# Attention units with 1280 keys: the row maximum is taken in two parts instead of one

## The chip, the cores and the metric

The kernel runs on the 8 cores of one Trainium2 chip. Each core works on its own share of the tokens and none waits for another. The metric is the time of one execution in microseconds (us), that of the slowest core. A core has five engines that run side by side and wait for each other by semaphores: TensorE (PE in the profile, its weight loads PEld), VectorE (DVE), ScalarE (ACT), GpSimd (POOL) and SyncE (SP). Matrix products land in PSUM, here a tile `m_ps` of eight banks of 512 fp32 columns.

## The reference, cut to what matters

Two layers: an even one (SSM branch and differential attention side by side), and an odd one (Fourier mixing). The change lies in the attention of the even layer, which has 8 heads with two score maps each:

```python
s = jnp.einsum('bqhmd,bkhmd->bhmqk', qi.astype(F32), kf) * (DH ** -0.5)
p = jax.nn.softmax(s, axis=-1)
a = p[:, :, 0] - lam * p[:, :, 1]
return jnp.einsum('bhqk,bkhe->bqhe', a, vf)
```

The softmax subtracts the maximum of each row of scores ahead of the exponential. A query with context sees 1280 keys (256 cached and 1024 of its own), one without sees the 256 of its own sequence.

## The kernel before

A core has 1536 tokens, 12 tiles of 128 queries. The attention stage goes through 96 **units**: unit i is head h = i // 12 and query tile t = i % 12. Tiles 0 to 7 are **long** units (kind 0, 1280 keys), tiles 8 to 11 **short** ones (kind 1, 256 keys). Each unit has two maps, m = 0 and 1, so there are 128 long row maxima and 64 short ones.

Every engine has its own list of instructions, written out by hand in the order in which it takes them. For unit j:

- **PE** (`scores`, L530): the scores of map m into banks 3m to 3m+2, for a long unit three matmuls of 512, 512 and 256 columns; only the last of them signals ("S"). They may start when the exponential of the unit ahead has read the same banks. Between the two maps come the matmuls of an earlier unit: `a_t` (L546, L547: transpose and combine the two maps, 10 blocks of 128 keys in rounds of 4, 4 and 2) and `pv` (L562, times V).
- **DVE** (`mx`, L1378): one reduction over the 1280 columns, which writes minus the maximum to a column of `nmx` ("nm"). Between the maps comes `comb` of the unit ahead (L1385, L1387, L1392: three small instructions, each waiting for the one ahead of it, that make the diagonal matrix `dg` for `a_t`). So the row of a unit on DVE is: mx(j,0), comb(j-1), mx(j,1). In heads 1 to 7 the normalisation of the head before is put in: `var` (L1399, L1401) ahead of mx(3,0), `ob` (L1408, 1536 columns) behind mx(3,1), and `yb` (L1415) behind mx of tiles 5, 6 and 7.
- **ACT** (`exps`, L953): the exponential of one map over all 1280 columns with `nmx` as bias and the row sum as a second result. Its row for a unit is: exps(j,0), two small reads of the output of unit j-2 (L752, L972), exps(j,1), three copies of `a_t`'s result of unit j-1 out of PSUM (L752).

A wait is a semaphore value of the engine waited for. `wait_own` waits for the engine's own last instruction to be done; `up` adds one to the engine's semaphore and, with a label, makes that value known to others.

Of the kernel before, what the change touches and what calls it, by code (L numbers as in the profile page):

```python
# [83 lines left out]
class Kern:  # L84


    def __init__(self, nc, dr, es, table):
        self.nc, self.dr, self.table = nc, dr, table

        def sb(name, shape, dt):  # L90
            return es.enter_context(nc.sbuf_tensor("m_" + name, shape, dt))
# [179 lines left out]
def pe_program(q, e, K):  # L271
# [244 lines left out]
    def attn():  # L516
        def scores(i, m):
            h, t, kind = unit(i)
            Qt, Kt = K.Qt[h % 2][m], K.Kt[h % 2][m]
            take(3 * m, 3 * m + 1, 3 * m + 2)  # L520
            if t == 0:
                q.wait_ge("Q", h, m)
                q.wait_ge("K", h, m)
                q.wait_ge("Kc", h, m)
                if h < 2:
                    q.wait_ge("mask", h, m)
            qs = slice(t * 128, (t + 1) * 128)
            if kind == 0:
                for (c0, n) in ((0, 512), (512, 512), (1024, 256)):
                    mm = e.matmul(K.bank(3 * m, 3)[:, c0:c0 + n], lhsT=Qt[:, qs], rhs=Kt[:, c0:c0 + n], start=True, stop=True)  # L530
            else:
                c0 = 1280 + 256 * ((t - 8) // 2)
                mm = e.matmul(K.bank(3 * m)[:, 0:256], lhsT=Qt[:, qs], rhs=Kt[:, c0:c0 + 256], start=True, stop=True)
            mm.then_inc(*q.up("S", i, m))
            for b in range(3 * m, 3 * m + 3):
                frees[b] = [("ex", i, m)]

        def a_t(i, some):
            h, t, kind = unit(i)
            q.wait_ge("dg", i)  # L540
            for r, b, k0, n in rounds(kind)[some]:
                take(b)
                for k in range(n):
                    ks = slice((k0 + k) * 128, (k0 + k + 1) * 128)
                    po = K.bank(b)[:, k * 128:(k + 1) * 128]
                    e.matmul(po, lhsT=K.Pm[i % 2][0][:, ks], rhs=K.identb[:], start=True, stop=False)  # L546
                    mm = e.matmul(po, lhsT=K.Pm[i % 2][1][:, ks], rhs=K.dg[i % 2][:], start=False, stop=True)  # L547
                mm.then_inc(*q.up("AT", i, r))
                frees[b] = [("ATv", i, r)]

        def pv(i):
            h, t, kind = unit(i)
            if t == 0:
                q.wait_ge("V", h)
                q.wait_ge("Vc", h)
            take(6)
            po = K.bank(6)[:, 384:512]
            tiles = [10 + 2 * ((t - 8) // 2), 11 + 2 * ((t - 8) // 2)] if kind else range(10)
            for k, vt in enumerate(tiles):
                if k % 4 == 0:  # L560
                    q.wait_ge("ATv", i, k // 4)
                mm = e.matmul(po, lhsT=K.AT[i % 2][:, k, :], rhs=K.V[h % 2][:, vt, :], start=(k == 0), stop=(k == len(tiles) - 1))  # L562
            mm.then_inc(*q.up("pv", i))
            frees[6] = [("O", i)]

        def yb_t(h, r):
            q.wait_ge("ob", h)
            take(7)
            for k in range(4):
                mm = e.transpose(K.bankb(7)[:, k * 128:(k + 1) * 128], K.ob[:, 4 * r + k, :], K.identb[:])  # L570
            mm.then_inc(*q.up("ybT", h, r))
            frees[7] = [("yb", h, r)]

        scores(0, 0)
        scores(0, 1)
        for i in range(NU + 8):
            if i + 1 < NU:
                scores(i + 1, 0)
            if 1 <= i <= NU:
                a_t(i - 1, slice(0, 2))  # L580
            if i + 1 < NU:
                scores(i + 1, 1)
            if 1 <= i <= NU:
                a_t(i - 1, slice(2, 3))
                pv(i - 1)
            h, o = divmod(i, 12)
            if h >= 1 and 4 <= o <= 6:
# [507 lines left out]
def dve_program(q, e, K):  # L1095
# [275 lines left out]
    def attn():  # L1371
        def mx(i, m):
            kind = unit(i)[2]
            q.wait_ge("S", i, m)
            if i >= 2:
                q.wait_ge("ex", i - 2, m)
            c = 2 * (i % 2) + m
            e.reduce_max(out=K.nmx[:, c:c + 1], in_=K.bank(3 * m, 3)[:, 0:256 if kind else 1280], axis=AX.X, negate=True).then_inc(*q.up("nm", i, m))  # L1378

        def comb(i):  # L1380
# [743 lines left out]
```

## Time and profile before

| What | us |
|---|---|
| median of 3 runs | 1880.45 (1878.66 to 1882.74) |
| the profiled execution | 1884.77 |
| its span, slowest of 8 cores (core 5) | 1883.2 |
| spans of the cores | 1871.6 to 1883.2 |
| attention stage of core 5, first long maximum to last exponential | 737.3 to 1169.2 |
| DVE busy in the span / ACT / PE | 1067.5 / 803.0 / 1433.2 |

The span runs from the first to the last instruction of a core; the profiled execution adds 1.6 us around it. In a row of the timeline the columns are: start in us from the span's start, duration in us, engine, line of the kernel, operation, written tile <- read tiles, shapes, and in square brackets how long the engine had been idle and what ended that. A row of a group has busy us and mean ns of one instruction behind the first bar, and idle time ahead of them behind the second. Several instructions of one kind in a row are merged ("x3"), their duration then is that of all.

### The profile page before, as it was taken

How to read it: one execution, taken by the hardware profiler on the slowest of the kernel's cores; microseconds unless marked ns; L12 is line 12 of the kernel's file. 1: busy time of each engine (PE TensorE's matmuls, PEld its weight loads, DVE VectorE, ACT ScalarE, POOL GpSimd, SP SyncE). 2: the span in 40 equal slices, each digit the busy share in tenths (PEclk: the TensorE clock that was granted, in tenths of full speed). 3: DMA queues.
4: the chain of work that ended last, by engine and by line, in shares of the span. 5: the costliest groups of instructions: out<-in, count | busy, mean ns of one | idle time of the engine just before them, and what ended most of it. 6: DMA issues, size and time to landing. Idle time of an engine off the chain costs nothing.

```text
span 1883.2 us, 26608 instructions; the slowest of 8 cores (1871.6 to 1883.2 us)
## 1 busy us (share of the span) xinstructions
PE 1433.2 (76%) x8800; PEld 755.9 (40%) x8800; DVE 1067.5 (57%) x1784; ACT 803.0 (43%) x1580; POOL 89.7 (5%) x127
## 2 busy tenths in 40 slices
PE   0049998787899677676677665891899999999796
PEld 0034544333444543444444443340444444444342
DVE  0668886995487546667766666686123311111087
ACT  0533433332423764888878877132433311111021
POOL 0000000000210030000000000000000000000000
PEclk9989999888999998889978888895999999999898
DMA  8272427355993696602222121337111104123433
GB/s 143 92 164 68 107 98 161 108 168 146 279 204 121 181 227 126 117 20 56 60 51 60 37 55 24 101 112 170 23 23 23 23 24 68 25 42 68 89 123 123
DMA packets 89446, 184.11 MB, mean 98 GB/s; under 512 B 22872, under 2 KB 51416, under 8 KB 82656
## 3 DMA queue, kind: packets, MB, share of 16 engines
q0 software_dynamic: 23568, 61.82, 20.7%
q1 hardware_dynamic: 65744, 120.59, 20.3%
q8 instruction: 74, 1.21, 0.3%
q14 instruction: 60, 0.49, 0.1%
HBM read 181.92 MB, written 59.10 MB: 128 GB/s over the span
## 4 chain that ended last, share of the span: by engine, by line
PE 40%; DVE 23%; ACT 12%; issue 10%; DMA 9%; SPq 4%; DVEq 1%; ACTq 0%; POOL 0%; POOLq 0%
PE m_ps L712 9%; ACT m_X L953 5%; PE m_ps L627 4%; PE m_ps L701 4%; DVE m_X L1240 3%; PE m_ps L664 3%; PE m_ps L345 3%; ACT m_Y L752 3%; PE m_ps L530 3%; DVE m_stats L1099 2%; DMA m_H<-lk 2%; DVE m_q L1333 2%; DMA m_X<-xin 2%; PE m_ps L562 2%; SPq L1694 2%
## 5 line engine op out<-in xcount | busy, mean ns | idle before, releaser
L752 ACT ACTIVATE m_Y<-m_ps 128x512 bf16<-128x512 f32 (+6 forms) x411 | 230.5, 588 | 204.5 <-PE m_ps L627 59.3
L1378 DVE TENSOR_REDUCE m_nmx<-m_ps 128x1 f32<-128x1280 f32 (+1 forms) x192 | 217.0, 1131 | 62.1 <-PE m_ps L530 45.0
L953 ACT ACTIVATE m_X<-m_ps,m_nmx 128x1280 bf16<-128x1280 f32 (+1 forms) x192 | 199.3, 1038 | 16.2 <-DVE m_rz L1385 12.0
L712 PE MATMUL m_ps<-m_X,m_wr 128*128 128x512 bf16 x768 | 173.6, 379 | 2.4 <-DMA m_X<-m_U 2.4
L1240 DVE TENSOR_TENSOR m_X<-m_Y 128x1024 f32<-128x1024 f32 x128 | 151.1, 1222 | 19.3 <-DMA s_opQ<-m_X 12.7
L530 PE MATMUL m_ps<-m_X 128*128 128x512 bf16 (+1 forms) x384 | 109.6, 402 | 64.7 <-ACT m_X L953 62.2
L1511 DVE SCALAR_TENSOR_TENSOR m_Y<-m_ps,m_bfno,m_X 128x512 bf16<-128x512 f32 x48 | 36.0, 751 | 214.8 <-PE m_ps L712 214.8
L752 ACT ACTIVATE m_X<-m_ps 128x128 f32<-128x128 f32 (+4 forms) x184 | 73.0, 409 | 153.0 <-PE m_ps L471 50.6
L546 PE MATMUL m_ps<-m_identb,m_X 128*128 128x128 bf16 x704 | 106.2, 233 | 20.2 <-ACT m_junk L972 13.9
L1048 ACT ACTIVATE m_X<-m_ps 128x512 f32<-128x512 f32 x48 | 28.7, 597 | 216.7 <-PE m_ps L701 216.7
L712 PEld LDWEIGHTS m_ps<-m_X,m_wr 128*128 128x128 bf16 x768 | 75.1, 98 | 93.3 <-issue 2.9
L297 PE MATMUL m_ps<-m_wr,m_sc 128*2 128x512 bf16 x96 | 26.6, 434 | 110.2 <-DVE m_subg L1521 110.2
L547 PE MATMUL m_ps<-m_dg,m_X 128*128 128x128 bf16 x704 | 106.7, 234 | 0.0
L345 PE MATMUL m_ps<-m_H,m_wr 128*128 128x512 bf16 x384 | 100.7, 418 | 1.6 <-ACT m_H L772 1.6
L612 PE MATMUL m_ps<-m_wr,m_Y 128*128 128x512 bf16 x384 | 86.5, 389 | 13.0 <-DMA m_wr<-wout_o 11.9
L562 PE MATMUL m_ps<-m_X,m_Y 128*128 128x128 bf16 x704 | 59.4, 228 | 47.1 <-ACT m_Y L752 47.1
L546 PEld LDWEIGHTS m_ps<-m_identb,m_X 128*128 128x128 bf16 x704 | 73.0, 105 | 53.3 <-issue 46.7
L701 PE MATMUL m_ps<-m_H,m_wr 128*128 128x512 bf16 x384 | 90.7, 379 | 0.5 <-ACT m_U L752 0.5
L471 PE MATMUL m_ps<-m_wr,m_H 128*128 128x512 bf16 x384 | 88.5, 384 | 0.0
L483 PE MATMUL m_ps<-m_H,m_wr 128*128 128x512 bf16 x384 | 86.2, 388 | 2.9 <-ACT m_Y L933 2.9
L627 PE MATMUL m_ps<-m_H,m_wr 128*128 128x512 bf16 x384 | 85.7, 384 | 1.6 <-ACT m_H L772 1.6
L1141 DVE TENSOR_TENSOR m_X<-m_X 128x1024 bf16<-128x1024 f32 (+1 forms) x84 | 65.4, 795 | 30.0 <-DMA m_X<-lam_im 21.5
(197 smaller groups left out, 2310.7 us busy)
## 6 DMA issues: line engine op xcount, KB each, us to landing
m_wr<-wmod POOLq DMA_DIRECT2D x12, 1024.0 KB, 16.9
m_wr<-win_e POOLq DMA_DIRECT2D x12, 1024.0 KB, 15.9
m_X<-xin SPq DMA_DIRECT2D x24, 512.0 KB, 4.4
s_opW<-m_Y SPq DMA_DIRECT2D x16, 512.0 KB, 3.5
s_opQ<-m_X SPq DMA_DIRECT2D x32, 256.0 KB, 4.0
m_Y<-s_opW SPq DMA_DIRECT2D x16, 512.0 KB, 9.4
m_wr<-win_o POOLq DMA_DIRECT2D x8, 1024.0 KB, 16.4
m_wr<-wfno POOLq DMA_DIRECT2D x8, 1024.0 KB, 10.3
```

Of the source, the lines that this page charges most:

```text
L345: mm = e.matmul(K.bank(b), lhsT=wv[:, kt, (h % 4) * 128:(h % 4 + 1) * 128], rhs=K.hT[:, kt, tb * 512:(tb + 1) * 512], start=(kt == 0), sto ...
L530: mm = e.matmul(K.bank(3 * m, 3)[:, c0:c0 + n], lhsT=Qt[:, qs], rhs=Kt[:, c0:c0 + n], start=True, stop=True)
L546: e.matmul(po, lhsT=K.Pm[i % 2][0][:, ks], rhs=K.identb[:], start=True, stop=False)
L547: mm = e.matmul(po, lhsT=K.Pm[i % 2][1][:, ks], rhs=K.dg[i % 2][:], start=False, stop=True)
L562: mm = e.matmul(po, lhsT=K.AT[i % 2][:, k, :], rhs=K.V[h % 2][:, vt, :], start=(k == 0), stop=(k == len(tiles) - 1))
L627: mm = e.matmul(K.bank(b), lhsT=wv[:, kt, c0:c0 + 128], rhs=K.hT[:, kt, tb * 512:(tb + 1) * 512], start=(kt == 0), stop=(kt == 7))
L701: mm = e.matmul(K.bank(b), lhsT=wz[:, kt, (ot % 4) * 128:(ot % 4 + 1) * 128], rhs=K.hT[:, kt, ts], start=(kt == 0), stop=(kt == 7))
L712: mm = e.matmul(K.bank(b), lhsT=wf[:, kt, (ot % 2) * 128:(ot % 2 + 1) * 128], rhs=K.mixedT[:, kt, ts], start=(kt == 0), stop=(kt == 15))
L752: e.activation(out=out, in_=in_, func=AF.Copy, scale=scale).then_inc(*q.up(*label))
L953: e.activation(out=K.Pm[i % 2][m][:, 0:n], in_=K.bank(3 * m, 3)[:, 0:n], func=AF.Exp, bias=K.nmx[:, c:c + 1], scale=1.0, accum_out=K.Z[:, ...
L1240: e.tensor_tensor(out=t.rearrange("q (g k m) -> q g k m", k=16, m=16), in0=tab[:, gs, :].unsqueeze(3).to_broadcast([128, 4, 16, 16]), in1= ...
L1378: e.reduce_max(out=K.nmx[:, c:c + 1], in_=K.bank(3 * m, 3)[:, 0:256 if kind else 1280], axis=AX.X, negate=True).then_inc(*q.up("nm", i, m))
```

## The change

For long units the maximum is taken in three instructions. The first score matmul (columns 0 to 511) gets a signal of its own, "S0". DVE waits for S0 and reduces these 512 columns to a column of a new tile `nm2`; then it waits for S and reduces the other 768 columns to a second column; then it waits for its own two reductions and takes the smaller of the two columns (both are negated) into `nmx`, which signals "nm" as before. Short units stay as they were. The wait for the exponential of unit i-2 moves from ahead of the reduction to ahead of the last of the three.

```diff
+        self.nm2 = sb("nm2", [128, 4], F32)
...
                     mm = e.matmul(K.bank(3 * m, 3)[:, c0:c0 + n], lhsT=Qt[:, qs], rhs=Kt[:, c0:c0 + n], start=True, stop=True)
+                    if c0 == 0:
+                        mm.then_inc(*q.up("S0", i, m))
...
             kind = unit(i)[2]
+            c = 2 * (i % 2) + m
+            if kind == 0:
+                q.wait_ge("S0", i, m)
+                e.reduce_max(out=K.nm2[:, 2 * m:2 * m + 1], in_=K.bank(3 * m), axis=AX.X, negate=True).then_inc(*q.up())
+                q.wait_ge("S", i, m)
+                e.reduce_max(out=K.nm2[:, 2 * m + 1:2 * m + 2], in_=K.bank(3 * m, 3)[:, 512:1280], axis=AX.X, negate=True).then_inc(*q.up())
+                if i >= 2:
+                    q.wait_ge("ex", i - 2, m)
+                q.wait_own()
+                e.tensor_tensor(out=K.nmx[:, c:c + 1], in0=K.nm2[:, 2 * m:2 * m + 1], in1=K.nm2[:, 2 * m + 1:2 * m + 2], op=ALU.min).then_inc(*q.up("nm", i, m))
+                return
             q.wait_ge("S", i, m)
             if i >= 2:
                 q.wait_ge("ex", i - 2, m)
-            c = 2 * (i % 2) + m
             e.reduce_max(out=K.nmx[:, c:c + 1], in_=K.bank(3 * m, 3)[:, 0:256 if kind else 1280], axis=AX.X, negate=True).then_inc(*q.up("nm", i, m))
```

VectorE, tile 3 and the beginning of tile 4 of head 1, before (m_ps is PSUM, m_dg0 and m_dg1 the diagonal matrices of `comb`, m_rs the factors of `ob`; in brackets the semaphores that the instruction waits for):

```order
L1378 TENSOR_REDUCE m_nmx<-m_ps 128x1 [waits pe_done]
L1385 RECIPROCAL m_rz1<-m_Z 128x1 [waits act_done]
L1387 SCALAR_TENSOR_TENSOR m_cmb<-m_Z,m_nlam,m_rz1 128x1 [waits dve_done]
L1392 TENSOR_SCALAR m_dg0<-m_identb,m_cmb 128x128 [waits dve_done]
L1378 TENSOR_REDUCE m_nmx<-m_ps 128x1 [waits pe_done]
L1408 TENSOR_TENSOR m_Y<-m_X,m_rs 128x1536 [waits pool_done]
L1378 TENSOR_REDUCE m_nmx<-m_ps 128x1 [waits pe_done]
L1385 RECIPROCAL m_rz1<-m_Z 128x1 [waits act_done]
```

The same place now, from `comb` on (line numbers are those of the changed file):

```order
L1405 TENSOR_SCALAR m_dg0<-m_identb,m_cmb 128x128 [waits dve_done]
L1380 TENSOR_REDUCE m_nm2<-m_ps 128x1 [waits pe_done]
L1382 TENSOR_REDUCE m_nm2<-m_ps 128x1 [waits pe_done]
L1386 TENSOR_TENSOR m_nmx<-m_nm2 128x1 [waits dve_done]
L1421 TENSOR_TENSOR m_Y<-m_X,m_rs 128x1536 [waits pool_done]
L1380 TENSOR_REDUCE m_nm2<-m_ps 128x1 [waits pe_done]
L1382 TENSOR_REDUCE m_nm2<-m_ps 128x1 [waits pe_done]
L1386 TENSOR_TENSOR m_nmx<-m_nm2 128x1 [waits dve_done]
L1398 RECIPROCAL m_rz1<-m_Z 128x1 [waits act_done]
```

Each maximum has become three instructions, and `ob` stands between six of them where it stood between two.

VectorE, the first long unit of head 1 behind the last short one of head 0, now (before, L1378 stood once in place of each three rows L1380 to L1386):

```order
L1391 TENSOR_REDUCE m_nmx<-m_ps 128x1 [waits pe_done]
L1380 TENSOR_REDUCE m_nm2<-m_ps 128x1 [waits pe_done]
L1382 TENSOR_REDUCE m_nm2<-m_ps 128x1 [waits pe_done]
L1386 TENSOR_TENSOR m_nmx<-m_nm2 128x1 [waits dve_done]
L1398 RECIPROCAL m_rz1<-m_Z 128x1 [waits act_done]
L1400 SCALAR_TENSOR_TENSOR m_cmb<-m_Z,m_nlam,m_rz1 128x1 [waits dve_done]
L1405 TENSOR_SCALAR m_dg1<-m_identb,m_cmb 128x128 [waits dve_done]
L1380 TENSOR_REDUCE m_nm2<-m_ps 128x1 [waits pe_done]
```

The short maximum ahead is unchanged; the first part of the next one stands directly behind it, ahead of `comb`, as the whole maximum did. On PE and ACT the rows are the same and stand in the same order; PE signals 128 times more.

## Rows read from the trace of the kernel before

**Rows 1.** The page: chain that ended last, by engine and by line.

```profile
PE 40%; DVE 23%; ACT 12%; issue 10%; DMA 9%; SPq 4%; DVEq 1%; ACTq 0%; POOL 0%; POOLq 0%
```

**Rows 2.** Busy time per engine over eight windows of about 54 us, the eight heads.

```profile
sum 432.00, PE 297.08 PEld 189.96 DVE 297.15 ACT 355.70 POOL 32.26; mean PE 37.14 PEld 23.75 DVE 37.14 ACT 44.46 POOL 4.03
```

**Rows 3.** Instruction groups by shape, VectorE, busy us and mean ns.

```profile
L1378 DVE TENSOR_REDUCE m_nmx<-m_ps 128x1 f32<-128x1280 f32 x128 | 190.3, 1488 | 45.1 <-PE m_ps L530 45.0
...
L1378 DVE TENSOR_REDUCE m_nmx<-m_ps 128x1 f32<-128x256 f32 x64 | 26.7, 418 | 17.0 <-PE m_ps L533 16.3 <-issue 0.2
```

**Rows 4.** Timeline of unit 3 to 5 of head 4: start, duration, instruction, idle before.

```profile
972.40 1.49 DVE L1378 TENSOR_REDUCE m_nmx<-m_ps 128x1 f32<-128x1280 f32 x1
...
973.80 1.75 DVE L1408 TENSOR_TENSOR m_Y<-m_X,m_rs 128x1536 bf16<-128x1536 f32 x1
...
974.22 0.70 PE L530 MATMUL m_ps<-m_X 128*128 128x512 bf16 x3 [0.59 <-ACT m_X L953]
...
974.61 1.32 ACT L953 ACTIVATE m_X<-m_ps,m_nmx 128x1280 bf16<-128x1280 f32 x1
...
975.47 1.48 DVE L1378 TENSOR_REDUCE m_nmx<-m_ps 128x1 f32<-128x1280 f32 x1
...
976.87 0.15 DVE L1385 RECIPROCAL m_rz<-m_Z 128x1 f32<-128x1 f32 x1
977.14 0.22 DVE L1387 SCALAR_TENSOR_TENSOR m_cmb<-m_Z,m_nlam,m_rz 128x1 f32<-128x1 f32 x1
...
977.46 1.32 ACT L953 ACTIVATE m_X<-m_ps,m_nmx 128x1280 bf16<-128x1280 f32 x1
...
977.63 1.48 DVE L1378 TENSOR_REDUCE m_nmx<-m_ps 128x1 f32<-128x1280 f32 x1
...
979.40 1.32 ACT L953 ACTIVATE m_X<-m_ps,m_nmx 128x1280 bf16<-128x1280 f32 x1
...
979.83 1.49 DVE L1378 TENSOR_REDUCE m_nmx<-m_ps 128x1 f32<-128x1280 f32 x1 [0.71 <-PE m_ps L530]
...
983.62 0.75 DVE L1415 SCALAR_TENSOR_TENSOR m_U<-m_ps,m_subg,m_Y 128x512 bf16<-128x512 bf16 x1 [0.15 <-PE m_ps L570]
```

**Rows 5.** Timeline: two short reductions one behind the other.

```profile
1006.48 0.75 DVE L1378 TENSOR_REDUCE m_nmx<-m_ps 128x1 f32<-128x256 f32 x2 [0.20 <-issue]
```

**Rows 6.** Timeline of the start of head 7, TensorE at half clock.

```profile
1116.77 1.23 PE L530 MATMUL m_ps<-m_X 128*128 128x512 bf16 x3 [0.40 <-ACT m_X L752]
...
1118.11 1.49 DVE L1378 TENSOR_REDUCE m_nmx<-m_ps 128x1 f32<-128x1280 f32 x1 [1.71 <-PE m_ps L530]
...
1119.69 1.33 ACT L953 ACTIVATE m_X<-m_ps,m_nmx 128x1280 bf16<-128x1280 f32 x1 [0.78 <-DVE m_rz L1385]
...
1120.26 1.48 DVE L1378 TENSOR_REDUCE m_nmx<-m_ps 128x1 f32<-128x1280 f32 x1
...
1121.84 1.33 ACT L953 ACTIVATE m_X<-m_ps,m_nmx 128x1280 bf16<-128x1280 f32 x1
...
1122.59 1.49 DVE L1378 TENSOR_REDUCE m_nmx<-m_ps 128x1 f32<-128x1280 f32 x1 [0.84 <-PE m_ps L530]
...
1124.17 1.33 ACT L953 ACTIVATE m_X<-m_ps,m_nmx 128x1280 bf16<-128x1280 f32 x1 [0.64 <-DVE m_rz L1385]
```

**Rows 7.** Timeline of the start of head 3, TensorE at full clock.

```profile
903.43 1.49 DVE L1378 TENSOR_REDUCE m_nmx<-m_ps 128x1 f32<-128x1280 f32 x1 [0.31 <-PE m_ps L530]
...
905.01 1.33 ACT L953 ACTIVATE m_X<-m_ps,m_nmx 128x1280 bf16<-128x1280 f32 x1
```

**Rows 8.** Waits of the attention stage: us in total, times, longest.

```profile
DVE m_nmx L1378 <- PE m_ps L530: 45.0, 63, 2.9
...
ACT m_X L953 <- DVE m_rz L1385: 12.0, 18, 1.8
```

**Rows 9.** Stretches of 8 us in head 4: busy time and granted clock (PEclk).

```profile
960.00:968.00 8.00, 6.10 (x34) 3.53 (x31) 6.31 (x10) 5.98 (x14) 0.00 (x0) 0.50 0.16 49
970.00:978.00 8.00, 5.65 (x67) 3.96 (x66) 7.32 (x11) 7.53 (x16) 3.85 (x5) 1.00 0.52 67
```

## The prediction

> **What bounds the kernel now.** I read four views. The chain of the page [rows 1] spreads over PE, DVE and ACT, so no engine bounds the whole span; the change touches the attention stage alone, and that is what has to be read. Busy time over its eight heads [rows 2]: ACT 44.46 us of 54 per head, DVE 37.14, PE 37.14; ACT is fullest, and DVE has 17 us to spare per head. Then the timeline of long units at full clock [rows 4]. Call M0, M1 the starts of the two maxima of a unit and E0, E1 the starts of its exponentials. E0 comes every 4.79 us (972.67 is one period ahead of 977.46 in that row), E1 stands 1.94 us behind E0 (979.40 − 977.46), and ACT has hardly a gap. DVE's own row is M0 to comb 1.40 (975.47 to 976.87), comb to M1 0.76, M1 to the next 1.40 (972.40 to 973.80): 3.56 of 4.79, with a stop for the scores ahead of the next unit (0.71 idle at 979.83). So in the middle of a head a maximum is ready before ACT asks: it has slack, not lateness. Two places are other. At a head's start, behind the short units, E0 follows the maximum directly: 1118.11 to 1119.69 and 1122.59 to 1124.17, both 1.58 [rows 6]. And behind L1408 (`ob`, 1.75 us) DVE is late: M1 at 977.63 plus 1.58 is 979.21, only 0.19 ahead of E1 at 979.40 [rows 4]. The waits [rows 8] say the same of sizes: DVE stood 45.0 us for score matmuls, but ACT stood only 12.0 us in the wait behind which the maximum hides (the profile puts it down to L1385, which starts as the maximum ends).
>
> **Price of a maximum in three instructions.** The two shapes give (1488 − 418) / 1024 = 1.045 ns per column and 0.150 us fixed [rows 3]. So 512 columns take 0.685, 768 take 0.953. Two short reductions in a row take 0.75, not 2 × 0.418 [rows 5]: the second starts 0.09 ahead of the first's end. The last instruction waits for its own engine; the like wait from L1385 to L1387 leaves 977.14 − 976.87 − 0.15 = 0.12 (with the unrounded 0.155, 0.11) [rows 4]. A two-input instruction on one column isn't in the trace; the nearest rows are L1385 with 0.15 and L1387 with 0.22 [rows 4], and I take 0.16, as it reads no more than the first plus a column. Then DVE is occupied for (0.685 − 0.09) + 0.953 + 0.11 + (0.16 − 0.09) = 1.73; with 0.22 it is 1.79; I take 1.75 against 1.40: **+0.35 per maximum**, 128 × 0.35 = 45 us of DVE time per core. From the first part's start to the exponential: 0.595 + 0.953 + 0.11 + 0.16 + 0.09 = 1.91, against 1.58 before (+0.33).
>
> **What the early start gives.** Of the scores' 1280 columns 768 come behind S0: 1.23 × 768/1280 = 0.7 us at half clock [rows 6], 0.4 at full [rows 4]; from the columns at 1.2 and 2.4 GHz, 0.64 and 0.32, which I take since the row's duration holds a fixed part. At full clock the first part (0.595) outlasts these 0.32: the maximum is ready 1.91 − 0.32 = 1.59 behind the scores, where it was 1.58: nothing gained. At half clock the first part is hidden, and 0.953 + 0.11 + 0.16 + 0.09 = 1.31 is left: **0.27 gained**, where DVE was free to start.
>
> **The middle of a head.** DVE's row becomes 2 × 1.75 + 0.76 = 4.26 of 4.79. It still fits: cost nothing, hidden by ACT's own row. With `yb` (L1415, 0.75 − 0.09 = 0.66 [rows 4]) it is 4.92, 0.13 too long per unit in three units per head; the slack behind M1 swallows this: 974.61 − 972.40 − 1.58 = 0.63 before [rows 4], 0.30 now, but not much more.
>
> **Behind L1408.** M1 of tile 3 starts as before; its end, and L1408, come 0.35 later, M0 of tile 4 is done after another 0.35, and M1's exponential after another 0.33. Less the slack of 0.19 that is 0.84 us; E1 of tile 4 is that much late, and ACT, without a gap behind it, never gets it back within the long units. Seven heads have L1408 (heads 1 to 7): 7 × 0.84 = **+5.9 us**. With 1.72 and 1.79 for the occupation it is 5.3 and 6.7.
>
> **The start of a head.** Replayed for head 7 [rows 6]: E0 of tile 0 moves from 1119.69 to 1119.42 (half clock, −0.27). M1 starts at 1120.0, E1 comes at 1121.9 (before 1121.84). The scores of tile 1 follow E0; the second part can start at 1122.33, E0 of tile 1 comes at 1123.63 instead of 1124.17: −0.54, which PE's row then carries into tile 2. At full clock, head 3 [rows 7], the same working loses: DVE's longer row moves M0 of tile 1 and with it E0 from 905.01 to about 905.29, +0.28. The other six heads, by the same working on their first two units: −0.28, −0.54, 0, −0.40, −0.17, −0.52. Sum **−2.2 us**; bounds −4.3 (all at −0.54) and +1 (the clock up earlier).
>
> **Sum.** The profiled execution has a span of 1883.2 and 1884.77 in all; 5.9 − 2.2 = +3.7 gives 1886.9 and 1888.5. The median of the runs is 4.3 below the profiled one; the forecast for the median is 1880.45 + 3.7, rounded **1884 us**, a loss of 0.2%. 0.2% (3.8 us) is about what a measurement of this kernel can tell from no change, so the forecast stands on that line.
>
> **A rule of the Trainium skill against the rows.** Two reductions overlap by 0.09 [rows 5]. The Trainium skill, "VectorE: DVE Perf Modes", section "The DRAIN you can't avoid", says that the next operation does not start until the pipeline has emptied, and among its rules that one should minimise the number of operations, not of semaphores. The row disagrees with the first half here and the sum keeps the overlap; the second half is what rival 1 makes of it.
>
> **Rivals.** *1. DVE becomes the bound of the long units* (slower). If the parts don't overlap, an occupation is 1.75 + 2 × 0.09 = 1.93, +0.53 each. Behind L1408: 3 × 0.53 − 0.19 = 1.4; the row with L1415 is 2 × 1.93 + 0.76 + 0.66 = 5.28, 0.49 too long, and some two of three such units show it: 2.4 per head, × 7 = 17, less 2.2: +14, **1895**. It decides from an occupation of about 1.85, where the L1415 units no longer recover. Against it: rows 5. For it: the wait on the own engine behind a reduction isn't in the trace, and its price is that of small instructions. The drain rule of the Trainium skill named above would lead to this case.
> *2. The clock.* PE at half clock has scores of 1.23 instead of 0.70 [rows 4, 6], and in head 4 the granted clock was 0.50 from 960 to 968 and 1.00 from 970 to 978, with PE busy 6.10 and 5.65 of 8 us [rows 9]. If the 0.84 us stop behind L1408 lets it fall for two units, each with two scores, that is 2 × 2 × 0.53 = 2.1 per head, × 7 = 15: **1899**. Against it: the busy shares hardly differ.
> *3. The early start wins* (faster). If all of ACT's 12.0 us are waits for a maximum, 18 of them [rows 8], at 0.27 each they give 4.9; the delay behind L1408 would shrink to 0.3 (2.1 in all) only with an occupation of 1.57, so the last instruction would have to cost next to nothing: −3, rather 0 to −6, **1877**.
> *4. The late E1 is absorbed.* The short units behind wait for other things (ACT has 9 us per head idle [rows 2]); if they swallow the 5.9, −2.2 is left, **1878**, no change that can be told. Against it: their chain starts from the same exponentials.
>
> **Chances.** The forecast, +3.7 with bounds +0.5 to +8: 0.60 (slower by over 0.2% 0.28, within 0.32). Rival 1 0.13, rival 2 0.05, both slower. Rival 3 0.12 (faster 0.08, within 0.04). Rival 4 0.10 (within 0.08, faster 0.02). Together faster 0.10, within 0.2% 0.44, slower 0.46. The range runs from 1876 to 1896: it holds the forecast's bounds, rival 4, most of rival 1 and the smaller half of rival 3, and leaves out rival 2 and the tails of the others.
>
> **What would show it.** In the new profile: reductions of about 0.69 and 0.95 and a last instruction of about 0.16, starting 0.11 behind the second part (price); DVE's busy time up by some 40 us; E0 period 4.79 still in tiles 2 and 3, but about 5.05 and 5.35 once each, from E0 of tile 3 to tile 4 and to tile 5 (L1408); E0 of tile 0 1.31 behind the scores' end at half clock (early start). It is wrong if the units with L1415 stretch too (rival 1), if the granted clock falls behind L1408 (rival 2), or if DVE's idle time ahead of the maxima shrinks without any exponential moving.

## The result and the profile after

| | before | after |
|---|---|---|
| median, us | 1879.6 (5 runs) | 1890.5 (5 runs) |
| ratio with its 95% interval | | 1.0052 [1.0034, 1.0070] |
| the profiled execution, us | 1884.77 | 1890.5 |
| its spans, us | 1871.6 to 1883.2 | 1866.3 to 1888.9 |

The split maximum makes the kernel 0.5% slower, by 9.8 us in 1880 (6.4 to 13.2). The forecast was 1884, inside 1876 to 1896, so the sign and the range hold, but the loss is more than twice the +3.7 of the sum. It also lies above the +8 that the prediction gave its own sum as upper bound (the interval holds 8); the range reaches that far only because it was drawn to take in most of rival 1, so that it held is in part luck. The medians are of all five executions; one of those after, 1965.9 us, had one die at a lower granted clock (0.86 to 0.87), and the ratio leaves it out.

The page after (slowest core, now core 1): busy time and the chain, which answers to [rows 1].

```profile
PE 1445.9 (77%) x8800; PEld 767.8 (41%) x8800; DVE 1099.0 (58%) x2040; ACT 803.6 (43%) x1580; POOL 89.7 (5%) x127
...
PE 42%; DVE 25%; ACT 12%; issue 9%; DMA 9%; SPq 2%; DVEq 1%; ACTq 0%; POOL 0%; POOLq 0%
```

DVE has 256 instructions more and 2 points more of the chain. That is all that the page tells; the stage has to be read. Groups by shape on core 5, which answer to [rows 3]:

```profile
L1382 DVE TENSOR_REDUCE m_nm<-m_ps 128x1 f32<-128x768 f32 x128 | 121.5, 949 | 0.0
L1380 DVE TENSOR_REDUCE m_nm<-m_ps 128x1 f32<-128x512 f32 x128 | 87.9, 687 | 12.0 <-PE m_ps L531 11.5 <-issue 0.2 <-PE m_ps L550 0.2
...
L1386 DVE TENSOR_TENSOR m_nmx<-m_nm 128x1 f32<-128x1 f32 x128 | 20.5, 160 | 13.3
```

Together 229.9 us where one reduction took 190.3: +39.6. DVE's idle time ahead of the maxima fell from 45.1 to 12.0, but 13.3 of new idle time stands ahead of the third instruction, where DVE waits for itself: idle time shrank by 19.8, half of what came as work. Who pays stands in the waits of the stage, which answer to [rows 8]:

```profile
ACT m_X L956 <- DVE m_nmx L1386: 22.5, 37, 1.5
...
DVE m_nm L1380 <- PE m_ps L531: 11.5, 18, 1.9
```

ACT now stands 22.5 us in 37 waits for the last of the three instructions, where it stood 12.0 in 18. The windows of the eight heads give DVE 40.81 us per head (37.14 before [rows 2]) and ACT 44.57 (44.46): the same work on ACT, in a longer stage.

```profile
sum 436.15, PE 294.57 PEld 189.32 DVE 326.46 ACT 356.56 POOL 30.53; mean PE 36.82 PEld 23.67 DVE 40.81 ACT 44.57 POOL 3.82
```

Head 4, tiles 3 and 4, on the same core as [rows 4]:

```profile
971.66 0.68 DVE L1380 TENSOR_REDUCE m_nm<-m_ps 128x1 f32<-128x512 f32 x1
971.81 1.32 ACT L956 ACTIVATE m_X<-m_ps,m_nmx 128x1280 bf16<-128x1280 f32 x1
972.26 0.95 DVE L1382 TENSOR_REDUCE m_nm<-m_ps 128x1 f32<-128x768 f32 x1
...
973.32 0.16 DVE L1386 TENSOR_TENSOR m_nmx<-m_nm 128x1 f32<-128x1 f32 x1
973.42 1.76 DVE L1421 TENSOR_TENSOR m_Y<-m_X,m_rs 128x1536 bf16<-128x1536 f32 x1
...
975.10 0.69 DVE L1380 TENSOR_REDUCE m_nm<-m_ps 128x1 f32<-128x512 f32 x1
...
976.75 0.16 DVE L1386 TENSOR_TENSOR m_nmx<-m_nm 128x1 f32<-128x1 f32 x1
976.93 0.16 DVE L1398 RECIPROCAL m_rz<-m_Z 128x1 f32<-128x1 f32 x1
977.01 1.33 ACT L956 ACTIVATE m_X<-m_ps,m_nmx 128x1280 bf16<-128x1280 f32 x1 [0.30 <-DVE m_nmx L1386]
...
977.70 0.68 DVE L1380 TENSOR_REDUCE m_nm<-m_ps 128x1 f32<-128x512 f32 x1
...
979.35 0.16 DVE L1386 TENSOR_TENSOR m_nmx<-m_nm 128x1 f32<-128x1 f32 x1
979.46 0.69 DVE L1380 TENSOR_REDUCE m_nm<-m_ps 128x1 f32<-128x512 f32 x1
979.61 1.33 ACT L956 ACTIVATE m_X<-m_ps,m_nmx 128x1280 bf16<-128x1280 f32 x1 [0.55 <-DVE m_nmx L1386]
```

This is the place of the loss. A maximum takes 1.83 where `comb` follows (975.10 to 976.93) and 1.76 where `ob` or a reduction follows (971.66 to 973.42, 977.70 to 979.46). From the first part to the exponential it is 1.91 both times (975.10 to 977.01, 977.70 to 979.61). From E0 of tile 3 to E1 of tile 4 it is 979.61 − 971.81 = 7.80, where it was 979.40 − 972.67 = 6.73: **+1.07**. ACT waits 0.30 and then 0.55 where it had no gap.

For the whole stage I took the start of every long exponential from the timelines of all eight cores. The table holds sums over the eight heads, means over the cores, in us; "3 to 5" runs from E0 of tile 3 to E0 of tile 5, "8 to 0" goes through the short units to the next head (seven of these), and "stage" from the first exponential to the last.

| kernel | stage | 0 to 2 | 2 to 3 | 3 to 5 | 5 to 8 | 8 to 0 of the next |
|---|---|---|---|---|---|---|
| before | 430.1 | 81.2 | 38.4 | 76.7 | 114.9 | 108.0 |
| after | 438.1 | 82.2 | 38.4 | 85.2 | 116.2 | 104.9 |
| tiles 3, 4 whole | 433.4 | 81.7 | 38.4 | 77.1 | 117.5 | 107.7 |
| without the third instruction | 424.7 | 77.5 | 38.4 | 76.8 | 114.9 | 105.6 |
| the third instruction twice | 475.7 | 87.1 | 39.2 | 95.0 | 127.1 | 115.1 |
| before, DVE busier | 433.1 | 80.7 | 38.4 | 82.6 | 115.2 | 105.1 |
| no early start | 455.7 | 87.0 | 38.6 | 88.7 | 118.9 | 111.4 |
| map 0 of tiles 0, 1 alone | 430.6 | 79.7 | 38.4 | 76.9 | 114.9 | 109.9 |
| the same, second time | 430.6 | 80.5 | 38.4 | 76.9 | 115.0 | 108.7 |
| `ob` on GpSimd | 441.9 | 80.9 | 38.6 | 87.1 | 117.0 | 107.1 |
| the same, third instruction with a scalar | 438.5 | 81.5 | 38.4 | 83.0 | 117.7 | 106.4 |
| before, `ob` on GpSimd | 440.9 | 81.1 | 38.4 | 87.9 | 115.1 | 106.8 |
| after, 30 instructions ahead | 438.5 | 81.8 | 38.3 | 85.6 | 115.8 | 106.0 |

In the kernel before, the three columns from tile 2 to 8 scatter by 0.03 to 0.05 between cores (standard deviation), so they can be read closely; in the kernel after, "3 to 5" scatters by 0.45. "0 to 2" scatters by 1.2 before and 0.5 after, and the last one by 2.6 and 2.8: it hangs on the clock in the short units (behind head 2 of the kernel before it is 14.2 on the core with a mean granted clock of 1.00, 17.3 to 17.4 on three with 0.73), and kernels with nothing changed there give 105.1 (before, DVE busier) and 108.0 (before). Parts of the kernel around the stage also differ between cores by 15 us (first exponential at 723.0 to 738.2 in after), and the time is that of the slowest core; so the table shows a mechanism sooner than the time does.

### The profile page after: what moved, and what is told of

It reads as the page before. It is cut to its first block, busy times and chain, and to the rows that moved or that the text cites. A ratio compares the mean times of both kernels' runs of the same rounds, so it can differ in the third digit from the quotient of the medians.

```text
span 1888.9 us, 27120 instructions; the slowest of 8 cores (1866.3 to 1888.9 us)
## 1 busy us (share of the span) xinstructions
PE 1445.9 (77%) x8800; PEld 767.8 (41%) x8800; DVE 1099.0 (58%) x2040; ACT 803.6 (43%) x1580; POOL 89.7 (5%) x127
## 4 chain that ended last, share of the span: by engine, by line
PE 42%; DVE 25%; ACT 12%; issue 9%; DMA 9%; SPq 2%; DVEq 1%; ACTq 0%; POOL 0%; POOLq 0%
PE m_ps L715 9%; ACT m_X L956 5%; PE m_ps L630 4%; PE m_ps L704 4%; ACT m_Y L755 3%; PE m_ps L667 3%; DVE m_X L1243 3%; PE m_ps L346 3%; PE m_ps L531 3%; DVE m_stats L1102 2%; DMA m_H<-lk 2%; DVE m_q L1336 2%; DMA m_X<-xin 2%; PE m_ps L565 2%; PE m_ps L615 2%
## 5 line engine op out<-in xcount | busy, mean ns | idle before, releaser
L549 PE MATMUL m_ps<-m_identb,m_X 128*128 128x128 bf16 x704 | 111.6, 239 | 19.4 <-ACT m_junk L975 15.0
L1382 DVE TENSOR_REDUCE m_nm<-m_ps 128x1 f32<-128x768 f32 x128 | 121.4, 949 | 0.0
L550 PE MATMUL m_ps<-m_dg,m_X 128*128 128x128 bf16 x704 | 112.1, 239 | 0.0
L346 PE MATMUL m_ps<-m_H,m_wr 128*128 128x512 bf16 x384 | 100.4, 417 | 1.6 <-ACT m_H L775 1.6
L1380 DVE TENSOR_REDUCE m_nm<-m_ps 128x1 f32<-128x512 f32 x128 | 87.9, 687 | 11.0 <-PE m_ps L531 10.2
L704 PE MATMUL m_ps<-m_H,m_wr 128*128 128x512 bf16 x384 | 90.7, 379 | 0.5 <-ACT m_U L755 0.5
L630 PE MATMUL m_ps<-m_H,m_wr 128*128 128x512 bf16 x384 | 84.0, 379 | 1.6 <-ACT m_H L775 1.6
L484 PE MATMUL m_ps<-m_H,m_wr 128*128 128x512 bf16 x384 | 83.4, 379 | 2.2 <-ACT m_Y L936 2.1
```

The costliest lines, as they stand in the source:

```text
L346: mm = e.matmul(K.bank(b), lhsT=wv[:, kt, (h % 4) * 128:(h % 4 + 1) * 128], rhs=K.hT[:, kt, tb * 512:(tb + 1) * 512], start=(kt == 0), sto ...
L630: mm = e.matmul(K.bank(b), lhsT=wv[:, kt, c0:c0 + 128], rhs=K.hT[:, kt, tb * 512:(tb + 1) * 512], start=(kt == 0), stop=(kt == 7))
L704: mm = e.matmul(K.bank(b), lhsT=wz[:, kt, (ot % 4) * 128:(ot % 4 + 1) * 128], rhs=K.hT[:, kt, ts], start=(kt == 0), stop=(kt == 7))
L1382: e.reduce_max(out=K.nm2[:, 2 * m + 1:2 * m + 2], in_=K.bank(3 * m, 3)[:, 512:1280], axis=AX.X, negate=True).then_inc(*q.up())
```

## The experiments

**Where the loss stands.** Tiles 3 and 4 in one instruction again:

```diff
-            if kind == 0:
+            if kind == 0 and i % 12 not in (3, 4):
                 q.wait_ge("S0", i, m)
```

> The changed kernel with the maxima of tiles 3 and 4 in one instruction again. Theory (the loss stands behind L1408 alone, where DVE's row is late): E0 of tile 3 to E0 of tile 5, 85.18 us over eight heads in the changed kernel, goes back to 76.7 to 77.2; the stage shortens by 8 to 8.4, and the time is 1880 to 1883, at most 0.2% from the kernel before. Rival (DVE is late wherever it is fuller; the split tiles left, 0 to 2 and 5 to 7, hand on their lateness): the same segment stays above 80, or tiles 5 to 8 grow from 116.2 to 120 and more, and the time stays above 1886.

Measured: 1883.96, ratio to before 1.0012 [0.9998, 1.0026]. Tiles 3 to 5 are back at 77.1. Most of the loss, 0.40 of 0.52%, goes with two of eight tiles, those around `ob`. But the stage is 4.7 us shorter and not 8 (2.8 us are given back in the column that scatters), and tiles 5 to 8 did not return to 114.9: they grew from 116.2 to 117.5, 14.65 per head in heads 1, 5 and 6 where it was 14.33 before. So the rival has a share. Head 5 on core 5, E0 of tile 5, M1 of tiles 5 and 7, and E1 of tile 7:

```profile
1037.57 0.68 DVE L1380 TENSOR_REDUCE m_nm<-m_ps 128x1 f32<-128x512 f32 x1
1037.73 1.32 ACT L956 ACTIVATE m_X<-m_ps,m_nmx 128x1280 bf16<-128x1280 f32 x1
...
1047.65 0.68 DVE L1380 TENSOR_REDUCE m_nm<-m_ps 128x1 f32<-128x512 f32 x1
...
1049.56 1.33 ACT L956 ACTIVATE m_X<-m_ps,m_nmx 128x1280 bf16<-128x1280 f32 x1
```

Two units of DVE's row, each with `yb`, take 1047.65 − 1037.57 = 10.08, where ACT's two take 9.58. E1 of tile 7 follows its maximum directly (1049.56 − 1047.65 = 1.91) and is 11.83 behind E0 of tile 5 in place of 2 × 4.79 + 1.94 = 11.52: 0.31 late.

**What of the three instructions does it.** The third one left out, so that the second part writes the shift itself (then the maximum of columns 512 to 1279 alone):

```diff
-                e.reduce_max(out=K.nm2[:, 2 * m + 1:2 * m + 2], in_=K.bank(3 * m, 3)[:, 512:1280], ...
                 if i >= 2:
                     q.wait_ge("ex", i - 2, m)
-                q.wait_own()
-                e.tensor_tensor(out=K.nmx[:, c:c + 1], ..., op=ALU.min).then_inc(*q.up("nm", i, m))
+                e.reduce_max(out=K.nmx[:, c:c + 1], in_=K.bank(3 * m, 3)[:, 512:1280], ...).then_inc(*q.up("nm", i, m))
```

> The changed kernel without the third instruction: the second part writes the shift of the exponential itself, so the first part's maximum is left out of the shift. Measured in the changed kernel, an occupation is 1.83 us where comb follows and the third instruction with its wait is 0.23 to 0.26 of it; without it, about 1.50 to 1.57 against 1.40 before. Theory (the long row behind L1408 is made of occupations): tiles 3 to 5 fall from 10.66 to about 9.7 to 9.9 per head (77.5 to 79.5 over eight heads, against 85.2 and 76.7 before), tiles 5 to 8 go back to 115, the head starts gain 0.25 more per maximum, and the time is 1874 to 1881. Rival (two reads of PSUM in two instructions cost by themselves, or waits for the scores replace the row): tiles 3 to 5 stay above 82 and the time above 1885.

Measured: 1879.17, ratio 0.9993 [0.9975, 1.0012]; stage 424.7, tiles 3 to 5 at 76.8. Its timeline behind `ob`, head 4, core 5:

```profile
956.86 0.68 DVE L1380 TENSOR_REDUCE m_nm<-m_ps 128x1 f32<-128x512 f32 x1
957.46 0.95 DVE L1384 TENSOR_REDUCE m_nmx<-m_ps 128x1 f32<-128x768 f32 x1
958.33 0.15 DVE L1396 RECIPROCAL m_rz<-m_Z 128x1 f32<-128x1 f32 x1
...
960.98 1.32 ACT L956 ACTIVATE m_X<-m_ps,m_nmx 128x1280 bf16<-128x1280 f32 x1
```

The occupation is 958.33 − 956.86 = 1.47, only 0.07 above the whole maximum, and E1 of tile 4 starts with no idle time in its row. So the split itself is nearly free: the third instruction with its wait makes 0.36 of the 0.43, and all of the loss in tiles 3 to 5. The stage is 5.4 us shorter than before, but the median falls by 2.3 only, with an interval that includes no change: beside the scatter of the slowest core, 5 us is little.

The other direction, the third instruction done twice (same numbers out):

```diff
+                e.tensor_tensor(out=K.nm2[:, 2 * m + 1:2 * m + 2], in0=K.nm2[:, 2 * m:2 * m + 1], in1=K.nm2[:, 2 * m + 1:2 * m + 2], op=ALU.min).then_inc(*q.up())
+                q.wait_own()
                 e.tensor_tensor(out=K.nmx[:, c:c + 1], ...
```

> The changed kernel with the third instruction, and its wait on its own engine, done twice; the same numbers come out. From the changed kernel's rows one such instruction with its wait is about 0.26 us, so an occupation becomes 1.83 + 0.26 = 2.09 where comb follows. Theory (rival 1 of the prediction: above some occupation DVE bounds the long units): DVE's row of a unit is 2 x 2.09 + 0.76 = 4.94, above the 4.79 of ACT, so tiles 2 and 3, untouched so far at 4.79, grow to about 4.95, tiles 3 to 5 grow from 10.66 to 11.4 to 11.8 per head, tiles 5 to 8 from 14.5 to 16 and more (three units with L1415 at 5.6), and the stage from 438 to 455 to 465. If DVE still has room that the row doesn't show, tiles 2 to 3 stay at 4.79 and tiles 5 to 8 below 15.

Measured (one execution): 1926.7, stage 475.7, more than the theory's 455 to 465. Timeline of tile 2 of head 4:

```profile
968.12 0.69 DVE L1380 TENSOR_REDUCE m_nm<-m_ps 128x1 f32<-128x512 f32 x1
...
969.78 0.16 DVE L1386 TENSOR_TENSOR m_nm<-m_nm 128x1 f32<-128x1 f32 x1
970.05 0.16 DVE L1388 TENSOR_TENSOR m_nmx<-m_nm 128x1 f32<-128x1 f32 x1
970.22 0.16 DVE L1400 RECIPROCAL m_rz<-m_Z 128x1 f32<-128x1 f32 x1
```

One more small dependent instruction is 970.05 − 969.78 = 0.27, and the occupation 2.10. Now the median period of tiles 2 and 5 is 4.87 and 4.88 where it was 4.79, tiles 6 and 7, with `yb` in their row, take 5.6 and 5.5, and tiles 3 to 5 some 12.1 per head. This is rival 1 of the prediction in the units without `yb`, and there it needs an occupation of 2.1; at 1.83 their periods were still 4.79. The units with `yb` lag at 1.83 already, as the run with tiles 3 and 4 whole shows.

**A fuller row without a split.** The kernel before with a reduction over 256 columns of SBUF behind each long maximum:

```diff
+        self.nm2 = sb("nm2", [128, 4], F32)
...
+            if kind == 0:
+                e.reduce_max(out=K.nm2[:, c:c + 1], in_=K.Dtab[:].rearrange("p a b -> p (a b)"), axis=AX.X, negate=True).then_inc(*q.up())
```

> The kernel before with one whole maximum per map as it was, and behind each long maximum one more VectorE instruction that nobody waits for (a reduction of 256 columns of a constant in SBUF, about 0.42 us, 0.33 of it not overlapped). The maximum itself is signalled as early as before, so only VectorE's occupation changes. Theory (occupation is what costs): three such instructions lie on the path behind L1408, 3 x 0.33 - 0.19 = 0.8 us per head, 5.6 us in seven heads; from E0 of tile 3 to E0 of tile 5 10.4 us instead of 9.59; tiles 5 to 8 stretch by 0.0 to 0.2. In all 5 to 9 us slower than before. Rival (the later readiness of the maximum itself is what costs): within 2 us of before, 9.59 stays.

Measured: ratio 1.0016 [0.9984, 1.0048]; tiles 3 to 5 at 82.6, 10.4 per head with `ob`, against 9.59.

```profile
967.10 1.32 ACT L954 ACTIVATE m_X<-m_ps,m_nmx 128x1280 bf16<-128x1280 f32 x1
967.17 1.48 DVE L1379 TENSOR_REDUCE m_nmx<-m_ps 128x1 f32<-128x1280 f32 x1
...
970.56 1.48 DVE L1379 TENSOR_REDUCE m_nmx<-m_ps 128x1 f32<-128x1280 f32 x1
971.96 0.41 DVE L1381 TENSOR_REDUCE m_nm<-m_Dtab 128x1 f32<-128x256 f32 x1
972.29 0.15 DVE L1388 RECIPROCAL m_rz<-m_Z 128x1 f32<-128x1 f32 x1
```

An occupation of 972.29 − 970.56 = 1.73, +0.33, with the exponential's own path untouched, costs 0.8 per head: 3 × 0.33 − 0.19 = 0.80. So occupation alone costs time. But the three are not those of the prediction's formula, which lets M1 of tile 3 start as before and counts two occupations and the exponential's path. Here M1 of tile 3 starts 0.07 behind E0 of tile 3 (967.17, 967.10), where it started 0.27 ahead of it (972.40, 972.67): the occupation ahead of it counts too, and that makes the third 0.33.

**What the early start is worth.** The three instructions, but the first also waits for all scores:

```diff
-                q.wait_ge("S0", i, m)
+                q.wait_ge("S", i, m)
                 e.reduce_max(out=K.nm2[:, 2 * m:2 * m + 1], ...
```

> The three instructions stay, but the first part waits for all three score matmuls (S) like the second: the early start alone is taken away. Theory (what counts is VectorE's row; the early start gives back part of it): the first part starts 0.32 us later at full TensorE clock and 0.64 at half clock wherever VectorE was waiting for it. Behind L1421 of each of seven heads another 0.3 us is lost (from E0 of tile 3 to E0 of tile 5 about 11.0 to 11.2 us instead of 10.8), and at the heads' starts every maximum is ready 1.9 us behind its scores instead of 1.3 to 1.6, so that tiles 0 to 2 take about 1 us more per head (11.2 instead of 10.3). In all 8 to 11 us slower than the changed kernel, 16 to 21 slower than before. Rival (the early start gives nothing, as the maximum has slack there): the same time as the changed kernel, within 3 us.

Measured: 1906.71, ratio 1.0124 [1.0086, 1.0163]; stage 455.7. Against the kernel after, the early start saves 17.6 us of the stage, where 8 to 11 were expected; 6.5 of it stands in the last column, which scatters, and 11.3 in the long units, in every column but tiles 2 to 3. It is real; without it the two further instructions cost 25.6.

The early start where it should pay, in map 0 of tiles 0 and 1 alone:

```diff
-            if kind == 0:
+            if kind == 0 and i % 12 < 2 and m == 0:
                 q.wait_ge("S0", i, m)
```

> The split only for map 0 of tiles 0 and 1 of each head (16 of 128 maxima), the others in one piece as before. Theory: the early start pays only where TensorE is at half clock and the exponential waits for the maximum, which is there; from E0 of tile 0 to E0 of tile 2 9.9 us in the mean instead of 10.15, E0 of tile 0 0.27 earlier at half clock, and the later tiles untouched (9.59 from tile 3 to 5). In all 2 to 4 us faster than before, which is at the edge of what can be told. Rival (the half-clock gain is taken back by the wait for the next matmuls): the same as before, with 10.1 to 10.2 in tiles 0 to 2.

> The kernel with the split in map 0 of tiles 0 and 1 alone, once more and in more rounds, to tell a gain of 0.2% from none. From the segments of its first run: tiles 0 to 2 shorter by 1.56 over eight heads, the E0 of tile 0 by 0.27 in each of seven heads (1.9), the rest untouched: 3.5 in all, which gives a ratio of 0.998. If the early start's gain is given back in the short units, where the clock decides, the ratio is 1.000 and the interval holds it.

Measured: 0.9979 [0.9954, 1.0003] and, measured again, 1.0011 [0.9994, 1.0029]. Tiles 0 to 2 are shorter by 1.6 and 0.7, the stage by nothing that shows (430.6 both times): what the head starts gain, the column of the short units gives back or hides; which of the two isn't shown. No version here is shown to beat the kernel before.

**`ob` off DVE.** If the row with `ob` is too long, `ob` could go to GpSimd, directly behind the `rs` that it waits for:

```diff
-            if h >= 1 and o == 3:
-                ob(h - 1)
...
+        q.wait_own()
+        if h:
+            q.wait_ge("ybT", h - 1, 2)
+        for (t0, p0, n) in seg_of(0, h):
+            e.tensor_tensor(out=K.ob[:, t0:t0 + n, :], ..., op=ALU.mult).then_inc(*q.up("ob", h))
```

> The changed kernel with the multiplication behind tile 3 (ob, L1421) moved from VectorE to GpSimd, behind the power that feeds it. Theory (the loss is made where L1421 meets a fuller VectorE row): from E0 of tile 3 to E0 of tile 5 back to 9.6 us, 8.4 us gained over the changed kernel in the mean of the cores, which leaves 0 to 2 us against before (what tiles 5 to 8 lose and the heads' starts win or lose). Rival (the loss is spread over all units or comes from the clock): 9.6 is not reached, or the gain is under 4 us. If GpSimd takes over 9 us for it, the transposes of tile 4 wait for it instead and the time grows.

Measured: 1896.54, ratio 1.0074 [1.0047, 1.0102]; tiles 3 to 5 at 87.1, worse than the 85.2 with `ob` on DVE. In most heads the third instruction is held (head 4, core 5):

```profile
969.84 2.75 POOL L1654 TENSOR_TENSOR m_Y<-m_X,m_rs 128x1536 bf16<-128x1536 f32 x1 [0.21 <-POOL m_rs L1649]
...
971.46 1.15 DVE L1386 TENSOR_TENSOR m_nmx<-m_nm 128x1 f32<-128x1 f32 x1
```

The third instruction, else 0.16, takes 1.15 and ends at 972.61, as GpSimd's multiplication does (972.59). The reductions beside it kept their 0.68 and 0.95. Such a head takes 10.4 for tiles 3 to 5, a little less than 10.66, so this is not yet what makes the run worse. That is 21 of the 56 heads, with 11.2 to 13.4: in 13 of them an instruction of `comb` is held instead, for 1.1 to 2.8 us (here in head 7), and in the other 8 the scores run at half clock (some 0.6 us for a matmul of 512 columns in place of 0.38).

```profile
1138.84 2.74 POOL L1654 TENSOR_TENSOR m_Y<-m_X,m_rs 128x1536 bf16<-128x1536 f32 x1 [0.21 <-PE m_ps L531]
1139.06 2.57 DVE L1405 TENSOR_SCALAR m_dg<-m_identb,m_cmb 128x128 bf16<-128x128 bf16 x1
```

The next run has the same with a third instruction that reads one operand as a per-partition scalar:

```diff
-                e.tensor_tensor(out=K.nmx[:, c:c + 1], in0=..., in1=..., op=ALU.min)
+                e.tensor_scalar_min(out=K.nmx[:, c:c + 1], in0=..., scalar1=...)
```

> ob on GpSimd as in the run before it, and the third instruction of a maximum reads one element per partition as a tensor and one as a per-partition scalar. Theory (a DVE instruction with two tensor inputs in SBUF is held while a GpSimd tensor_tensor runs; one with a single tensor input isn't): the third instruction beside GpSimd's multiplication takes 0.15 to 0.25 us instead of 1.15, tiles 3 to 5 take 9.6 per head (76.7 to 78 over eight heads, against 87.1 with two tensor inputs and 85.2 with ob on DVE), and the time falls to 1878 to 1883. Rival (any small SBUF instruction on DVE is held beside GpSimd): the third instruction stays near 1.1 us there, tiles 3 to 5 stay near 87 and the time near 1893.

and with it a control, the kernel before with `ob` on GpSimd:

> The kernel before with ob on GpSimd, a control for the two runs with the split maximum: DVE has no two-input instruction in SBUF in the row of a long unit except L1398 and the like, and M1 of tile 3 is no longer behind L1408. If 0.19 us of slack is all that stood there before, tiles 3 to 5 stay at 9.59 per head (76.7 over eight) and the time within 0.2% of the kernel before. Rival: GpSimd's 2.75 us multiplication holds comb or mul instructions of DVE, and tiles 3 to 5 grow to 10 per head and more.

Measured: 1895.09, ratio 1.0064 [1.0043, 1.0085], for the first; 1901.5 in its profiled execution for the second, with tiles 3 to 5 at 87.9. Both missed. Head 3 and head 6 of the first, core 5:

```profile
908.43 2.81 DVE L1405 TENSOR_SCALAR m_dg<-m_identb,m_cmb 128x128 bf16<-128x128 bf16 x1
...
1076.15 0.25 DVE L1405 TENSOR_SCALAR m_dg<-m_identb,m_cmb 128x128 bf16<-128x128 bf16 x1
...
1077.97 0.21 DVE L1386 TENSOR_SCALAR m_nmx<-m_nm 128x1 f32<-128x1 f32 x1
```

```profile
908.45 2.74 POOL L1654 TENSOR_TENSOR m_Y<-m_X,m_rs 128x1536 bf16<-128x1536 f32 x1 [0.22 <-PE m_ps L550]
...
1076.66 2.75 POOL L1654 TENSOR_TENSOR m_Y<-m_X,m_rs 128x1536 bf16<-128x1536 f32 x1 [0.21 <-POOL m_rs L1649]
```

The theory's part on the third instruction holds: 0.21 in the middle of the multiplication (1077.97), and 0.21 or 0.22 throughout the run. But `comb`'s scaling of the identity (L1405) is held in its place: 2.81 instead of 0.25 where the multiplication starts with it, as its twin in the control is (2.71). Where it is done before the multiplication starts (1076.15), nothing is held, and the unit pays nothing for the split: tiles 3 to 5 of that head take 9.59. This agrees with the Trainium skill, "SBUF — State Buffer", section "Who interferes with whom", which says that a DVE instruction with two SBUF inputs, or a `tensor_scalar` in a mode that uses both ports, shares a port pair with GpSimd, and that whoever starts first keeps the other waiting whole. In head 3 the two start 0.02 apart, so these rows don't show which came first, and no row shows in which mode L1405 ran.

**Stops that nothing explains.** On all eight cores of the kernel after DVE stands still at the same instructions:

```profile
1085.79 0.16 DVE L1398 RECIPROCAL m_rz<-m_Z 128x1 f32<-128x1 f32 x1
1086.43 0.22 DVE L1400 SCALAR_TENSOR_TENSOR m_cmb<-m_Z,m_nlam,m_rz 128x1 f32<-128x1 f32 x1 [0.48 <-DVE m_rz L1398]
```

The two stand some 0.1 apart elsewhere. Here, in head 6, it is 0.48, nothing that the second waits for came late, and tiles 3 to 5 take 11.03 instead of 10.66. Thirty small instructions were put at the start of DVE's program:

```diff
+        self.pad = sb("pad", [128, 30], F32)
...
+    for n in range(30):
+        e.memset(K.pad[:, n:n + 1], 0.0).then_inc(*q.up())
     prep_small()
```

> The changed kernel with 30 memsets more at the start of DVE's program. In the changed kernel DVE stands still for 0.24 to 0.48 us at the same instructions on all eight cores, with no wait that explains it; those instructions lie multiples of about 58 to 59 apart in its program. Theory (the stop belongs to a position in the program): all the places move to instructions about 30 earlier in the units, so the stop of head 6 at L1400 of tile 3 goes and tiles 3 to 5 of head 6 fall from 11.03 to about 10.66. Rival (the stop belongs to what these instructions wait for): the places stay, and head 6 keeps 11.03. The total time hardly tells them apart, 1887 to 1894 in both.

Measured: 1889.2 in the profiled execution. The stop of head 6 is gone:

```profile
1009.29 0.16 DVE L1387 TENSOR_TENSOR m_nmx<-m_nm 128x1 f32<-128x1 f32 x1 [0.46 <-DVE m_nm L1383]
...
1085.83 0.16 DVE L1399 RECIPROCAL m_rz<-m_Z 128x1 f32<-128x1 f32 x1
1086.10 0.22 DVE L1401 SCALAR_TENSOR_TENSOR m_cmb<-m_Z,m_nlam,m_rz 128x1 f32<-128x1 f32 x1
```

A stop of 0.46 stands at another instruction, in tile 0 of head 5 (1009.29), and in head 6 the two instructions are 0.11 apart again (1085.83 + 0.16 to 1086.10), with 10.66 for tiles 3 to 5 on this core and four others (11.35 on three). So the stop of head 6 is not tied to what its instruction waits for, and a place in the program fits better than a dependency. They did not all move by 30 instructions, as the theory said; why not, and what happens at these places, wasn't settled.

## Why the prediction was right in its sign and short in its size

- **Price of a maximum.** Parts of 0.687 and 0.949 for 0.685 and 0.953, a third instruction of 0.160 for 0.16, and 1.91 from the first part to the exponential: as worked out. DVE's busy time rose by 29.3 over the eight heads (297.15 to 326.46), not by some 40, as the 0.1 ahead of the third instruction is idle time. The occupation of 1.75 holds where `ob` or a reduction follows (1.76), but is 1.83 where `comb` follows: the reciprocal starts 0.02 behind the third instruction's end, where it overlapped the long reduction by 0.08. I had let the next instruction overlap the third always.
- **Behind `ob`: the step that failed, by size.** +0.84 per head was forecast; the plain heads 1, 4 and 7 have +1.07: M1 of tile 3 starts 0.12 later against E0 (the fuller row ahead), then 0.36 + 0.43 for the two maxima, 0.02 for `ob` and `comb`, 0.33 for the exponential's path, less the slack of 0.19. The prediction let M1 of tile 3 start as before. That 0.12 is what M0 of tile 3, ahead of it, leaves: it is 0.43 longer, `comb` adds 0.01, and it starts 0.32 earlier against E0, as it waits for 512 columns only:

```profile
970.24 1.49 DVE L1378 TENSOR_REDUCE m_nmx<-m_ps 128x1 f32<-128x1280 f32 x1 [1.00 <-PE m_ps L530]
```

```profile
969.06 0.69 DVE L1380 TENSOR_REDUCE m_nm<-m_ps 128x1 f32<-128x512 f32 x1 [0.29 <-PE m_ps L531]
```

  The first, of the kernel before, is 2.43 ahead of E0 (972.67), the second, of the kernel after, 2.75 (971.81). So the early start pays at full clock too, where the prediction had it gain nothing: it cuts DVE's idle time. Seven heads make 7.5; stops (0.14 and 0.37 in heads 3 and 6), the two heads whose `ob` comes in two pieces (+0.07 each) and the few cases of rival 2 bring it to 8.4 in place of 5.9. Periods of 5.20 and 5.46 stand where 5.05 and 5.35 were forecast.
- **The middle of a head, and the units with `yb`.** Free, as forecast: 4.79 in tile 2, and +0.06 to 0.07 for tiles 5 to 8 in heads 1, 2, 3 and 5. But for the units with `yb` the reason given fails. DVE's row there is 5.08 and 5.01 (head 5, core 5, M1 of tiles 5, 6 and 7 at 1036.62, 1041.70 and 1046.71), not 4.92, and the slack of 0.30 doesn't cover two such units. They are nearly free because tiles 3 and 4 have made ACT late already: M1 of tile 5 starts 0.42 ahead of E0 (1037.04). With tiles 3 and 4 whole it starts 0.16 ahead, and E1 of tile 7 comes 0.31 late. The +1.3 in that column comes mostly from heads 4 and 7 (+0.42 and +0.36) and from three cores in head 6; what heads 4 and 7 lost went with the 30 instructions put ahead (14.75 and 14.69 became 14.39, while head 1 went from 14.40 to 14.74), so it was stops.
- **Head starts: missed.** The gain of 0.27 at half clock is there. Head 3 of the kernel after:

```profile
898.05 1.25 PE L531 MATMUL m_ps<-m_X 128*128 128x512 bf16 x3
...
898.76 0.69 DVE L1380 TENSOR_REDUCE m_nm<-m_ps 128x1 f32<-128x512 f32 x1 [0.37 <-PE m_ps L531]
...
900.72 1.33 ACT L956 ACTIVATE m_X<-m_ps,m_nmx 128x1280 bf16<-128x1280 f32 x1 [0.52 <-DVE m_nmx L1386]
...
903.31 1.33 ACT L956 ACTIVATE m_X<-m_ps,m_nmx 128x1280 bf16<-128x1280 f32 x1 [0.55 <-DVE m_nmx L1386]
...
905.08 1.33 ACT L956 ACTIVATE m_X<-m_ps,m_nmx 128x1280 bf16<-128x1280 f32 x1
```

  E0 comes 900.72 − 899.30 = 1.42 behind the scores' end; it was 1119.69 − 1118.00 = 1.69 [rows 6]. (The 1.31 of the prediction left out the 0.1 from a matmul to DVE.) But E1 comes 2.59 behind E0, not the 2.48 of the replay: DVE's row, 1.83 for a maximum and 0.77 for `comb`, now sets it. So E0 of tile 1 stands 4.36 behind E0 of tile 0 whatever the clock, and 4.71 with a stop; before it was 3.95 at full clock and 4.48 at half. Tiles 0 to 2 lost 1.0 us over the heads, about as much as that column scatters between cores; against that stand at most 7 × 0.27 = 1.9. The forecast was −2.2, so the starts gave under 1 us instead.
- **The rivals.** Rival 1 (DVE bounds the units) comes at an occupation of 2.1 for units without `yb`, not at 1.83, and no run lies between. For units with `yb`, for which its point was put at 1.85, a part of it shows at 1.83, with tiles 3 and 4 whole. Rival 2 (the clock) shows in tiles 3 to 5 of 3 of 56 heads, 11.35 and 11.46; in the one on core 1, head 2, the granted clock is 0.50 from 868.93 to 870.93, behind the stop. Rival 3 lost: the early start shortens the stage only without the third instruction. Rival 4 (the short units swallow the delay) isn't shown: their column scatters by 2.6 and 2.8 between cores.
- **The rule that was weighed.** Two reductions overlap here too: the first of tile 3 ends at 971.66 + 0.68, 0.08 behind the start of the second. But the third instruction, which waits for its own engine, starts at 973.32, 0.11 behind the second's end. By these rows a wait on the own engine costs 0.19 against no wait. The prediction set the overlap against the Trainium skill, "VectorE: DVE Perf Modes", section "The DRAIN you can't avoid"; but that section adds that a next operation that is not held starts earlier, so the rows and the Trainium skill agree on the overlap. The same section of the Trainium skill reports of a row of copies that the semaphores between them cost nothing extra; the measurement here, 0.19, differs. The Trainium skill's advice on that page, under "Rules for kernel authors", to keep the number of operations low fits: +0.36 per maximum is one small operation, though 0.19 of it is its wait.

## What to carry to other kernels

Splitting an operation to start it earlier costs what joins the parts again: here a 0.16 us instruction with its wait held the engine 0.36 us, and that decided, not the two parts. Price it at the place where the engine's row has the least room, with what stands ahead and behind it, for there the delay adds up at each occupation; an average of free time (DVE 17 us per head) says nothing on it. And before work is moved to an idle engine, look at what the busy one runs beside it.

## What was not expected of the hardware

- GpSimd's 2.75 us multiplication held a 0.16 us instruction of DVE for 1.15 us and a 0.25 us one for 2.81 us, while reductions from PSUM beside it took their 0.68 and 0.95.
- A small instruction that depends on the one ahead on its own engine costs DVE 0.27 us, though it runs 0.16.
- DVE stops for 0.24 to 0.48 us at fixed places of its program, the same on all eight cores. The kernel before has such stops too (0.26 us in head 3 and 0.24 us in head 4, ahead of L1392), but its long units from tile 2 to 6 keep 4.79 to 4.83 in heads 1 to 7.
